# The prompts' three-tap filters, moved from TensorE to ScalarE and VectorE

### What is the reference?

```python
def short_conv3(u, w, b, grid_w):
    B, L, C = u.shape
    if grid_w is not None:
        rows = L // grid_w
        u = u.reshape(B, rows, grid_w, C)
    pad = [(0, 0)] * (u.ndim - 2) + [(1, 1), (0, 0)]
    up = jnp.pad(u, pad)
    n = u.shape[-2]
    y = up[..., 0:n, :] * w[0] + up[..., 1:n + 1, :] * w[1] + up[..., 2:n + 2, :] * w[2] + b
    return y.reshape(B, L, C)
...
    u = short_conv3(hu, conv_w, conv_b, grid_w).astype(f32)
    hv, hx1, hx2 = jnp.split(u, 3, axis=-1)
...
    z = hx1 * long_conv(hv, kers[0], hb[0])
    z = hx2 * long_conv(z, kers[1], hb[1])
```

### What was edited?

For `c0` and `c1`, TensorE's `cv` stage is gone. ScalarE reads the projection from PSUM and writes middle tap times it plus bias, in f32, to one of two buffers `CT`. VectorE adds the outer taps, reading the projection from the same PSUM bank: seven operations per chunk, the last writing bf16 to where the folded transposes read. The taps are scaled beforehand (`taps`). The bank is now set free by VectorE's last operation, and ScalarE may write a buffer `CT` again only after VectorE's filter of two chunks earlier.

```diff
@@ tensor_program
         def cv(t, ch):
+            if GROUP[t] == 0:
+                return
...
-                pe.matmul(p4[:, :, 0, 1:128], lhsT=tap[0], rhs=u4[:, :, 0, 0:127], start=False, stop=False)
-                pe.matmul(p4[:, :, 1, 0:127], lhsT=tap[0], rhs=u4[:, :, 1, 1:128], start=False, stop=False)
-                pe.matmul(p4[:, :, 1, 127:128], lhsT=tap[0], rhs=u4[:, :, 0, 127:128], start=False, stop=False)
-                pe.matmul(p4[:, :, 0, 0:127], lhsT=tap[2], rhs=u4[:, :, 0, 1:128], start=False, stop=False)
-                pe.matmul(p4[:, :, 1, 1:128], lhsT=tap[2], rhs=u4[:, :, 1, 0:127], start=False, stop=False)
-                ins = pe.matmul(p4[:, :, 0, 127:128], lhsT=tap[2], rhs=u4[:, :, 1, 127:128], start=False, stop=True)
...
         def trc(t, ch):
...
-            pe.wait_ge(A.sem, A["cv", t, ch])
+            pe.wait_ge(V.sem, V["cv", t, ch])
@@ scalar_program
         def hu(t, ch):
...
             act.wait_ge(P.sem, P["hu", t, ch])
+            if t != "own":
+
+                if (t, ch) not in (("c0", 0), ("c0", 1)):
+                    act.wait_ge(V.sem, V["cv", t, ch - 2] if ch >= 2 else V["cv", "c0", 10 + ch])
+                elif ch == 0:
+                    act.wait_ge(V.sem, V["tapc"])
+                row = 1 if ch >= 8 else 0
+                bias = cbt[:, ch:ch + 1] if ch < 4 else CSC[:, row, 4 + ch % 4:5 + ch % 4]
+                act.activation(out=CT[ch % 2], in_=B["hu", t, ch], func=AF.Identity, bias=bias, scale=TAPC[:, ch, 1:2]).then_inc(A.sem, 1); A("u", t, ch)
+                return
@@ vector_program
+        def cv(t, ch):
+            if GROUP[t]:
+                return
+            u = B["hu", t, ch].rearrange("p (s b t) -> p s b t", s=2, b=2)
+            c = CT[ch % 2].rearrange("p (s b t) -> p s b t", s=2, b=2)
+            if ch < 8:
+                if ch >= 2:
+                    v.wait_ge(P.sem, P["trc", t, ch - 2])
+                out = CV[t, ch % 2]
...
+            t0, t2 = TAPC[:, ch, 0:1], TAPC[:, ch, 2:3]
+            add = lambda dst, tap, src, to: v.scalar_tensor_tensor(out=dst, in0=src, scalar=tap, in1=to, op0=ALU.mult, op1=ALU.add)
+            v.wait_ge(A.sem, A["u", t, ch])
+
+            add(c[:, :, 0, 1:128], t0, u[:, :, 0, 0:127], c[:, :, 0, 1:128]).then_inc(V.sem, 1); V("cva", t, ch)
+            add(c[:, :, 1, 0:127], t0, u[:, :, 1, 1:128], c[:, :, 1, 0:127]).then_inc(V.sem, 1); V("cvb", t, ch)
+            add(c[:, :, 1, 127:128], t0, u[:, :, 0, 127:128], c[:, :, 1, 127:128]).then_inc(V.sem, 1); V("cvc", t, ch)
+            v.wait_ge(V.sem, V["cva", t, ch])
+            add(out[:, :, 0, 0:127], t2, u[:, :, 0, 1:128], c[:, :, 0, 0:127]).then_inc(V.sem, 1); V("cvd", t, ch)
+            add(out[:, :, 0, 127:128], t2, u[:, :, 1, 127:128], c[:, :, 0, 127:128]).then_inc(V.sem, 1); V("cve", t, ch)
+            v.wait_ge(V.sem, V["cvc", t, ch])
+            v.tensor_copy(out=out[:, :, 1, 0:1], in_=c[:, :, 1, 0:1]).then_inc(V.sem, 1); V("cvf", t, ch)
+            add(out[:, :, 1, 1:128], t2, u[:, :, 1, 0:127], c[:, :, 1, 1:128]).then_inc(V.sem, 1); V("cv", t, ch)
+            B.emptied("dve", "hu", t, ch)
```

More of the change, by code:

```diff
@@ L154, in stage_order @@
             9: [("sq", "c1", k) for k in range(4)], 10: [("sq", "c1", k) for k in range(4, 8)], 11: [("rms", "c1")] + [("h", "c1", k) for k in range(3)],
-            12: [("h", "c1", k) for k in range(3, 8)] + [("decay",)]}
+            12: [("h", "c1", k) for k in range(3, 8)] + [("decay",), ("taps",)]}
     for p in range(14):
@@ L342, in lay_out @@
     MV = SM[:, 600:616].rearrange("p (a b) -> p a b", a=8)
+    TAPC = SM[:, 208:244].rearrange("p (a b) -> p a b", a=12)
     RST = SM[:, 616:624]; NMR = SM[:, 624:632]
@@ L364, in lay_out @@
         for i in range(2):
-            UB[t, i] = UB["own", i]
-            CV[t, i] = UB["oth", i]
+            CV[t, i] = CV["oth", i]
+    CT = [fl(102400, 512), fl(103424, 512)]
     PMC = {t: bf(38400 + 4096 * i, 4, 512) for i, t in enumerate(("c0", "c1"))}
@@ L545, in cv @@
             pe.matmul(py, lhsT=tap[1], rhs=u, start=True, stop=False)
[L546 to L552, removed]
-                pe.matmul(p4[:, :, 0, 1:128], lhsT=tap[0], rhs=u4[:, :, 0, 0:127], start=False, stop=False)
-                pe.matmul(p4[:, :, 1, 0:127], lhsT=tap[0], rhs=u4[:, :, 1, 1:128], start=False, stop=False)
-                pe.matmul(p4[:, :, 1, 127:128], lhsT=tap[0], rhs=u4[:, :, 0, 127:128], start=False, stop=False)
-                pe.matmul(p4[:, :, 0, 0:127], lhsT=tap[2], rhs=u4[:, :, 0, 1:128], start=False, stop=False)
-                pe.matmul(p4[:, :, 1, 1:128], lhsT=tap[2], rhs=u4[:, :, 1, 0:127], start=False, stop=False)
-                ins = pe.matmul(p4[:, :, 0, 127:128], lhsT=tap[2], rhs=u4[:, :, 1, 127:128], start=False, stop=True)
-            ins.then_inc(P.sem, 1); P("cv", t, ch)
+            u3 = u.rearrange("p (s t) -> p s t", s=8); p3 = py.rearrange("p (s t) -> p s t", s=8)
+            previous, following = (tap[0], tap[2]) if t == "own" else (tap[2], tap[0])
+            pe.matmul(p3[:, :, 1:64], lhsT=previous, rhs=u3[:, :, 0:63], start=False, stop=False)
+            pe.matmul(p3[:, :, 0:63], lhsT=following, rhs=u3[:, :, 1:64], start=False, stop=True).then_inc(P.sem, 1); P("cv", t, ch)
         def folded(ps, own, oth, ch, sign):
@@ L978, in cv @@
         def cv(t, ch):
-            l = 1 if t in ("own", "oth") else 0
+            if GROUP[t] == 0:
+                return
             act.wait_ge(P.sem, P["cv", t, ch])
@@ L982, in cv @@
                 if ch >= 2:
-                    act.wait_ge(P.sem, P["trc", t, ch - 2] if l == 0 else P["trm", ch - 2])
+                    act.wait_ge(P.sem, P["trm", ch - 2])
                 out = CV[t, ch % 2]
             else:
-                if ch == 8 and t == "own":
+                if ch == 8:
                     act.wait_ge(V.sem, V["csc", "s", 1])
                     act.wait_ge(P.sem, P["norm", 9, 1])
-                elif ch == 8 and t == "c0":
-                    act.wait_ge(P.sem, P["kd", 1, "s", 3, 2])
                 out = Z2[t][:, ch - 8, :]
@@ L994, in cv @@
             else:
-                row = 2 * l + (ch >= 8)
+                row = 2 + (ch >= 8)
                 scale, bias = CSC[:, row, ch % 4:ch % 4 + 1], CSC[:, row, 4 + ch % 4:5 + ch % 4]
@@ L1284, in hu, with taps @@
             B.emptied("dve", "hu", t, ch)
+        def taps():
+            v.tensor_copy(out=TAPC, in_=cwt).then_inc(V.sem, 1); V("tap0")
+            v.wait_ge(V.sem, V["tap0"])
+            for o in range(2):
+                v.wait_ge(V.sem, V["csc", "c", o])
+                part = TAPC[:, 4 + 4 * o:8 + 4 * o, :]
+                v.tensor_tensor(out=part, in0=part, in1=CSC[:, o, 0:4].unsqueeze(2).to_broadcast([128, 4, 3]), op=ALU.mult).then_inc(V.sem, 1); V(*(("tapc",) if o else ("tap1",)))
+        def cv(t, ch):
+            if GROUP[t]:
+                return
+            u = B["hu", t, ch].rearrange("p (s b t) -> p s b t", s=2, b=2)
[4 more added lines that the diff above has]
+                out = CV[t, ch % 2]
+            else:
+                if ch == 8 and t == "c0":
+                    v.wait_ge(P.sem, P["kd", 1, "s", 3, 2])
+                out = Z2[t][:, ch - 8, :]
+            out = out.rearrange("p (s b t) -> p s b t", s=2, b=2)
+            t0, t2 = TAPC[:, ch, 0:1], TAPC[:, ch, 2:3]
[11 more added lines that the diff above has]
+            B.emptied("dve", "hu", t, ch)
         def trm(ch):
@@ L1558, in vector_program @@
         v.wait_ge(V.sem, V["nsgn"])
-        stages = dict(z=z, decay=decay, eo=eo, mx=mx, srow=srow, sums=sums, ada=ada, mod1=lambda: scales("a1", A1, 8, n1g, 3), mod2=mod2, kd=kd, sq=sq, h=h, hu=hu, trm=trm,
+        stages = dict(z=z, decay=decay, eo=eo, mx=mx, srow=srow, sums=sums, ada=ada, mod1=lambda: scales("a1", A1, 8, n1g, 3), mod2=mod2, kd=kd, sq=sq, h=h, hu=hu, taps=taps, cv=cv, trm=trm,
                       prod=prod, inv1=inv1, inv2=inv2, cprod=cprod, cinv1=cinv1, cinv2=cinv2, tables=tables, kvo=kvo, so=so, kdec=kdec, cdec=cdec, kv=kv,
@@ L1714, in sync_program @@
         sp.dma_start(out=RC, in_=rc_d.rearrange("p (a b) -> p a b", a=6)).then_inc(L_rc.sem, 16); L_rc("all")
-        sp.wait_ge(P.sem, P["cv", "c1", 11])
+        sp.wait_ge(V.sem, V["cv", "c1", 11])
         sp.wait_ge(P.sem, P["trc", "c1", 7])
```

### What did one profiled run look like?

One profiled execution on the slowest core, in us unless ns is written; L12 is line 12 of the kernel. 1 busy time (PEld: TensorE's weight loads), 2 busy tenths in 40 slices (PEclk: granted clock), 3 DMA queues, 4 the chain that ended last, 5 costly groups with the idle time before them and its releaser, 6 DMA issues.

```text
span 1019.5 us, 15293 instructions; the slowest of 8 cores (1015.1 to 1019.5 us)
## 1 busy us (share of the span) xinstructions
PE 949.1 (93%) x5072; PEld 448.1 (44%) x5072; DVE 478.1 (47%) x907; ACT 406.5 (40%) x710; POOL 85.5 (8%) x107
## 2 busy tenths in 40 slices
PE   4769998999998979999997999999999999999995
PEld 1224454355543435555453444444444444444442
DVE  4882756914256486645685555532122222322223
ACT  3774677453770333464536544332113111131111
POOL 5723000000010101000000200200000000000000
PEclk9858999999998989999999999999999999999999
DMA  9982671380069534944140698599410002100022
GB/s 178 221 142 64 143 166 42 62 176 2 1 97 130 63 42 61 164 78 94 53 136 21 119 216 161 119 179 168 73 52 11 32 23 71 42 10 32 32 74 102
DMA packets 73764, 93.07 MB, mean 91 GB/s; under 512 B 2936, under 2 KB 49720, under 8 KB 73434
## 3 DMA queue, kind: packets, MB, share of 16 engines
q0 software_dynamic: 47952, 45.88, 31.7%
q1 hardware_dynamic: 25738, 46.23, 14.8%
HBM read 123.29 MB, written 14.68 MB: 135 GB/s over the span
## 4 chain that ended last, share of the span: by engine, by line
PE 85%; DVE 6%; ACT 3%; issue 3%; DMA 2%; another core or an unknown queue 1%; DVEq 0%; SPq 0%; ACTq 0%; POOLq 0%
PE ps L848 22%; PE ps L859 11%; PE ps L534 7%; PE ps L799 7%; PE ps L680 5%; PE ps L826 4%; PE ps L673 3%; PE ps L815 3%; PE ps L510 3%; PE ps L602 3%; PE ps L629 2%; DMA arena<-w_ada 1%; PE ps L617 1%; PE ps L462 1%; PE ps L513 1%
## 5 line engine op out<-in xcount | busy, mean ns | idle before, releaser
L848 PE MATMUL ps<-arena 128*128 128x512 bf16 x1056 | 228.9, 379 | 0.0
L848 PEld LDWEIGHTS ps<-arena 128*128 128x128 bf16 x1056 | 103.4, 98 | 125.6 <-issue 1.7
L1533 DVE TENSOR_TENSOR arena<-ps,arena 128x512 bf16<-128x512 f32 x66 | 45.6, 691 | 170.8 <-PE ps L848 170.8
L859 PE MATMUL ps<-arena 128*128 128x512 bf16 x528 | 114.5, 379 | 0.0
L1123 ACT ACTIVATE arena<-ps 128x512 f32<-128x512 f32 x66 | 39.3, 595 | 145.9 <-PE ps L848 145.5
L534 PE MATMUL ps<-arena 128*128 128x512 bf16 x352 | 85.2, 388 | 6.9 <-DMA arena<-w_in 6.9
L1112 ACT ACTIVATE arena<-arena 128x512 f32<-128x512 f32 x48 | 30.2, 630 | 146.2 <-DVE arena L1511 127.3
L799 PE MATMUL ps<-arena 128*128 128x512 bf16 x384 | 87.9, 379 | 0.0
L1511 DVE SCALAR_TENSOR_TENSOR arena<-ps,sm,arena 128x512 f32<-128x512 f32 x48 | 36.0, 749 | 97.8 <-PE ps L859 82.6
L859 PEld LDWEIGHTS ps<-arena 128*128 128x128 bf16 x528 | 51.6, 98 | 62.3
L680 PE MATMUL ps<-arena 128*128 128x512 bf16 x288 | 68.2, 386 | 0.0
(11 more groups left out here) (225 smaller groups left out, 1277.6 us busy)
## 6 DMA issues: line engine op xcount, KB each, us to landing
arena<-w_f POOLq DMA_DIRECT2D x10, 1024.0 KB, 34.5
arena<-xT SPq DMA_DIRECT2D x4, 2048.0 KB, 20.7
arena<-w_ada POOLq DMA_DIRECT2D x16, 512.0 KB, 8.4
arena<-w_in POOLq DMA_DIRECT2D x8, 1024.0 KB, 17.8
arena<-xT SPq DMA_DIRECT2D x24, 256.0 KB, 8.1
x1s<-arena SPq DMA_DIRECT2D x24, 256.0 KB, 7.4
arena<-x1s SPq DMA_DIRECT2D x24, 256.0 KB, 2.6
yT<-arena SPq DMA_DIRECT2D x24, 256.0 KB, 2.0
```

The lines of the kernel that those rows point to most:

```text
L848: ins = pe.matmul(ps, lhsT=w[cb][:, k, c:c + 128], rhs=HT[t][:, k, :], start=k == 0, stop=k == 7)
L859: ins = pe.matmul(ps, lhsT=WF2[k][:, oc * 128:(oc + 1) * 128], rhs=UT[:, k, :], start=k == 0, stop=k == 21)
L1533: v.tensor_tensor(out=UT[:, ch, :], in0=B["fb", t, ch], in1=SA[ch % 2], op=ALU.mult).then_inc(V.sem, 1); V("ut", t, ch)
```

### What were the times without the change?

| what | value |
|---|---|
| device time, median of 3 runs | 1018.43 us |
| the profiled execution's own time | 1021.02 us |
| its span on the slowest core | 1019.5 us (cores 1015.1 to 1019.5) |
| busy: TensorE / VectorE / ScalarE | 949.1 / 478.1 / 406.5 us |
| chain that ended last: TensorE / VectorE / ScalarE | 85% / 6% / 3% |
| `c0` projections on TensorE begin; `inv1`; `c1` | 206.30; 241.61; 255.42 us |
| VectorE's last operation of `inv1` | starts 257.48, 0.42 us |
| 215 to 235 us (`c0`): busy TensorE / VectorE / ScalarE | 20.0 / 0.32 / 11.79 us |
| 262 to 290 us (`c1`): busy TensorE / VectorE / ScalarE | 27.81 / 6.28 / 25.05 us |
| granted TensorE clock, 207 to 300 us | 1.00 |
| TensorE's `inv2` (L629) waiting for VectorE's product (L1304) | 4.9 us, once |

### What happened to the run time?

Run time stayed within half a per cent, down by 0.49%.

The changed kernel takes 1014.6 us, against 1018.77 us before (the median of seven timings, three of them the ones above); the ratio is 0.9951 with a 95% interval from 0.9935 to 0.9967, so it is faster by about half a per cent.

What follows compares the result with a forecast made beforehand. TensorE was taken to bound the kernel where the change acts; 17.0 us leave it. The first set gains 8.5 us, VectorE limits the second (some 31 us plus 2), the end comes 9 to 10 us earlier: 1009 us, range 1003 to 1018.

Steps and rivals of the forecast that it cites:

- TensorE's part of the second prompt set: Second prompt set: 33.4 us on TensorE before, less 8.5 us for the dropped filters, leaving 24.9 us.
- That TensorE would be rid of the filter: Both prompt sets: 24 filters of 0.71 us leave TensorE, 17.0 us; the first set gains the whole 8.5 us.
- A filter's cost on VectorE: Per chunk on VectorE, four operations of 254 elements and three of two: 1.7 to 2.1 us, below TensorE's remaining 2.17 us.
- That VectorE would set the second set's end: Second prompt set: VectorE becomes the limit, some 31 us against 24.9 us on TensorE.
- About 2 us of stalls at the decay tables: Second prompt set: table operations on VectorE, waiting for ScalarE in the same order, add perhaps 2 us.
- 31 of work: Second prompt set, VectorE: twelve chunks at 2.0 us and 7.2 us of tables, some 31 us.
- The path to a slower end: Both sets: at 2.8 us per chunk VectorE falls behind, products begin about 5 us later, kernel 1023 us; slower 0.10.

### Why was the prediction right, and half of its gain did not come?

The forecast was 1009 us, faster, in a range of 1003 to 1018 us; the kernel took 1014.6 us. The direction was right, and the time lies in the upper part of the range; of some 9.4 us of gain 4.2 came. A ratio of 0.9951 lies at the border of two of the outcomes that were given chances, faster by over 0.5% (0.68) and within 0.5% (0.22), and its interval does not decide between them. (TensorE's part of the second prompt set, 33.4 us in the forecast's sum, is 33.1 us in the trace before, from 255.42 to 288.53; nothing hangs on the difference.)

- **That TensorE would be rid of the filter: right.** A chunk of the first prompt set took TensorE 2.88 us and takes 2.17 us; the set's stretch went from 36.27 to 28.07 us, a gain of 8.2 us where 8.5 were forecast.
- **A filter's cost on VectorE, 1.7 to 2.1 us: right.** It is 1.88 us. It was bounded from an operation of 512 elements with its scalar in SBUF (749 ns) and one of 128 elements (0.21 us start to start); in the timelines its last operation, 254 wide, is followed 0.39 us after it starts (256.58 to 256.97 us). The Trainium skill, page "Vector Engine (DVE) Microarchitecture Reference", section 5.2, gives about 1.04 ns per column and 75 ns per instruction; by that 254 columns would take, as an estimate, 0.34 us, so the trace is 0.05 us longer.
- **That VectorE would set the second set's end: right.** The first product starts as soon as VectorE has issued the last filter, where it used to wait 5.96 us for its transform.
- **About 2 us of stalls at the decay tables: wrong, and this is the term that failed.** A decay table is a side task in the second prompt set: exponentials on ScalarE, then three short operations on VectorE. VectorE stood idle 9.4 us ahead of the eight tables (9.7 on core 0), and the stretch grew from 35.51 to 39.5 us where the forecast had some 33 us, 31 of work and 2 of stalls. The work itself was near the forecast, 30.1 us. The forecast took the tables as work to be added and their waits as a small extra. In fact four of the eight, the first two and the last two, stood between a chunk's projection and the filter of the chunk before, and 8.5 of the 9.4 us were theirs. At these places a filter waited for the table, the table for ScalarE's exponentials, these for ScalarE's write of the later chunk, and that (but for the first table) for a buffer freed by the previous filter. The loop was closed, and the two engines took turns.
- **The cause is shown.** With nothing altered but the place of the tables in the order of stages, each right behind a chunk's filter, the idle time fell to 1.06 us, the stretch to 30.69 us, and the kernel took 1004.5 to 1005.1 us. With a third buffer between the two engines, and the tables where the change had them, the stretch was still 37.55 us and the kernel took 1011.2 to 1012.4 us: the loop then closed through TensorE, and TensorE lost half of its clock for a while on seven of the eight cores. (On the one that kept it the stretch was 35.94 us.) With only the first set moved, the kernel took 1009.51 us, 5 us less than with both sets moved, because the second stretch stayed at 35.2 us.

The path to a slower end that the forecast had named, a filter of 2.8 us, did not come about. The gain was lost to waiting, not to work.

### What carries over to other kernels?

When a stage moves to another engine, look not only at that engine's load but at what stands beside the stage in its program order: an engine that runs in order and waits for a side task holds up the main task whose operands are ready. Place a side task so that the operands it waits for are made while the engine does main work, which here meant behind the filter and not ahead of it, and, on the engine that makes the operands, ahead of a write that itself has to wait; a deeper buffer cuts only one path of such a loop. A forecast should follow one round of the new dependences in time, across all engines, before it writes down a sum of busy times.

### What did the runs show of the hardware that was not expected?

In the changed kernel TensorE's clock fell at a wait for another engine. Granted clock by stretch, core 0 after: the columns are the stretch, its length, busy time of TensorE, weight loads, VectorE, ScalarE and GpSimd, then the granted clock, the DMA share and GB/s.

```profile
252.00:254.00 2.00, 0.00 (x0) 0.00 (x0) 1.77 (x7) 0.48 (x2) 0.00 (x0) 1.00 0.00 0
254.00:256.00 2.00, 0.96 (x9) 0.99 (x10) 0.90 (x4) 1.01 (x3) 0.00 (x0) 0.52 0.00 0
...
258.00:260.00 2.00, 2.00 (x11) 0.94 (x10) 2.00 (x9) 0.38 (x1) 0.00 (x0) 0.50 0.00 0
260.00:262.00 2.00, 2.00 (x11) 0.98 (x10) 1.15 (x7) 2.00 (x7) 0.00 (x0) 0.77 0.03 8
```

TensorE's timeline in the same stretch:

```profile
255.04 0.27 PE L558 MATMUL ps<-arena 128*128 128x128 bf16 x1 [3.24 <-DVE arena L1312]
...
255.85 3.62 PE L535 MATMUL ps<-arena 128*128 128x512 bf16 x8
259.38 0.27 PE L558 MATMUL ps<-arena 128*128 128x128 bf16 x1
```

TensorE waited 3.24 us for a filter, and from 254 to some 261 us it was granted half of full speed, 1.2 GHz: the projection that began at 255.85 was followed by its successor stage at 259.38, after 3.53 us, where one at 217.16 was followed after 1.72 us (218.88). With the tables moved, TensorE's longest wait for a filter in this set was 1.1 us and the granted clock stayed at 1.00 throughout it, on all eight cores. But the wait alone did not decide it: with the third buffer, core 1 waited the same 3.25 us and kept a clock of 1.00, while it fell to 0.50 on the other seven.

The 8.8 us that the moved tables gave back are not the clock's. In the changed kernel the clock fell on every core, on core 4 only from 259 us on, behind all that its third table had waited for on TensorE. Yet core 4's first three tables, at full clock, waited 2.94, 1.56 and 0.56 us, the same as on five cores where it had fallen earlier; the last two tables' waits, 2.44 and 1.56 us, came at full clock on all. Only a longer wait at the third table on cores 0 and 2 (0.85 us) and at the fifth on core 4 (1.19 us, 0.33 elsewhere) can be put down to it. The stretch was 39.47 to 39.78 us on seven cores and 40.56 on core 4, so by this comparison the clock cost the second set 1.1 us at most there.
